# A larger share of a projection's weights split ahead of time, by way of memory

**Profile.** One profiled execution on the slowest core, in us unless ns is written; L12 is line 12 of the kernel. 1 busy time (PEld: TensorE's weight loads), 2 busy tenths in 40 slices (PEclk: granted clock), 3 DMA queues, 4 the chain that ended last, 5 costly groups with the idle time before them and its releaser, 6 DMA issues.

```text
span 2177.6 us, 37662 instructions
## 1 busy us (share of the span) xinstructions
PE 2123.5 (98%) x14180; PEld 1982.0 (91%) x14180; DVE 1545.6 (71%) x1531; ACT 1165.5 (54%) x1461; POOL 37.5 (2%) x56
## 2 busy tenths in 40 slices
PE   7999999999999999999999999899999999999997
PEld 7999998999999999999999999799999999999997
DVE  7757647667766766766777889978665765765766
ACT  5644445545555545555554888765444444544454
POOL 0000000000000000000000012000000000000000
PEclk9999999999999999999999999999999999999999
DMA  6544334466777878778778866255666666666664
GB/s 227 176 125 128 111 111 141 131 210 213 269 271 275 284 265 283 267 277 287 262 283 299 325 239 245 78 192 197 209 198 199 203 196 207 195 202 203 196 206 139
DMA packets 127878, 464.18 MB, mean 213 GB/s; under 512 B 14496, under 2 KB 14880, under 8 KB 127776
## 3 DMA queue, kind: packets, MB, share of 16 engines
q1 hardware_dynamic: 112608, 408.22, 56.4%
q10 hardware_dynamic: 14400, 52.44, 6.1%
q0 software_dynamic: 768, 2.10, 0.5%
HBM read 427.04 MB, written 35.65 MB: 212 GB/s over the span
## 4 chain that ended last, share of the span: by engine, by line
PE 85%; DVE 11%; ACT 2%; issue 1%; DMA 1%; DVEq 0%; SPq 0%; ACTq 0%
PE ps L1267 42%; PE ps L1269 21%; PE ps L1242 4%; PE ps L1244 4%; PE ps L1246 4%; PE ps L1396 3%; DVE rest L1082 2%; PE ps L1338 2%; DVE wlo L742 2%; DVE work L1105 1%; DVE rest L1090 1%; PE ps L1391 1%; ACT whi L355 1%; PE ps L1317 1%; PE ps L1319 1%
## 5 line engine op out<-in xcount | busy, mean ns | idle before, releaser
L742 DVE TENSOR_TENSOR wlo<-raw,whi 128x1024 fp32r<-128x1024 f32 x672 | 818.4, 1223 | 401.6 <-ACT whi L355 384.7
L355 ACT ACTIVATE whi<-raw 128x1024 fp32r<-128x1024 f32 x672 | 708.6, 1057 | 571.4 <-PE ps L1269 497.3
L1267 PE MATMUL ps<-hid,whi 128*128 128x512 f32 x2240 | 734.5, 382 | 1.8 <-DVE hid L1172 1.8
L1267 PE MATMUL ps<-xg,whi 128*128 128x512 f32 x2048 | 671.8, 382 | 0.4 <-ACT sq_part L401 0.4
L1269 PE MATMUL ps<-hid,wlo 128*128 128x256 f32 x2240 | 610.6, 273 | 0.0
L1269 PE MATMUL ps<-xg,wlo 128*128 128x256 f32 x2048 | 558.2, 273 | 0.0
L1267 PEld LDWEIGHTS ps<-hid,whi 128*128 128x128 f32 x2240 | 423.3, 189 | 61.7 <-issue 2.7
L1267 PEld LDWEIGHTS ps<-xg,whi 128*128 128x128 f32 x2048 | 387.1, 189 | 54.5 <-ACT sq_part L401 0.7
L1269 PEld LDWEIGHTS ps<-hid,wlo 128*128 128x128 f32 x2240 | 430.1, 192 | 0.0
L1269 PEld LDWEIGHTS ps<-xg,wlo 128*128 128x128 f32 x2048 | 393.2, 192 | 0.1
L1242 PE MATMUL ps<-xg,whi 128*128 128x256 f32 x768 | 221.7, 289 | 12.1 <-DVE wlo L742 12.1
(11 more groups left out here) (236 smaller groups left out, 2033.2 us busy)
## 6 DMA issues: line engine op xcount, KB each, us to landing
raw<-in_wts SPq DMA_DIRECT2D x704, 512.0 KB, 4.7
pre_raw<-in_pw ACTq DMA_DIRECT2D x32, 512.0 KB, 10.2
pw_hi<-pre_hi ACTq DMA_DIRECT2D x32, 512.0 KB, 6.8
pw_lo<-pre_lo ACTq DMA_DIRECT2D x32, 512.0 KB, 8.4
whi<-pw_hi SPq DMA_DIRECT2D x32, 512.0 KB, 5.2
wlo<-pw_lo SPq DMA_DIRECT2D x32, 512.0 KB, 6.1
x<-in_xt SPq DMA_DIRECT2D x4, 512.0 KB, 8.4
x<-in_xt ACTq DMA_DIRECT2D x4, 512.0 KB, 6.1
```

What stands on the lines that cost most here:

```text
L355: nc.scalar.activation(whi[:, i % SPLIT].rearrange("p a b -> p (a b)"), raw[:, r, HALF * (i % 2):HALF * (i % 2) + HALF], ACT.Copy).then_in ...
L742: tt(wlo[:, i % SPLIT].rearrange("p a b -> p (a b)"), raw[:, i // 2 % RAW, HALF * (i % 2):HALF * (i % 2) + HALF], whi[:, i % SPLIT].rearra ...
L1267: mm(ps[:, 4 * par + n, :], whi[:, r, k, cols], woven_parts(operand[:, kt]), start=(kt == 0), stop=False)
```

**Old kernel.**

| | before |
|---|---|
| time, median of 3 runs | 2178.35 us (2175.86 to 2178.73) |
| profiled execution, its own time / its span | 2179.36 / 2177.6 us |
| PE, DVE, ACT busy, share of the span | 98%, 71%, 54% |
| 740 to 840 us (first MLP): PE, DVE, ACT busy of 100 us | 100.00, 68.51, 51.33; DMA share 0.78, 270 GB/s |
| 1200 to 1240 us (projection): PE, DVE, ACT busy of 40 us | 40.00, 33.97, 34.19; DMA share 0.91, 342 GB/s |
| first and last split product of the projection (L1317) start | 1179.5, 1369.9 us |
| last plain product (L1338) starts | 1376.9 us |
| granted clock, 440 to 1360 us | 0.99 to 1.00 |

**Reference program.**

```python
x = x + sq_relu_mlp(rmsnorm(x, f_norm[0]), f_w1[0], f_w2[0])     # 2048 -> 8192 -> 2048, the first MLP
h = rmsnorm(x, o_norm)
z = h @ pw1 + pw1_b                                              # 2048 -> 4096, the first projection
z = z[..., :2048] * sigmoid(z[..., 2048:])
z = causal_dwconv(z, dw) + dw_b                                  # width 31
z = silu(layernorm(z, ln_g, ln_b))
x = x + (z @ pw2 + pw2_b)
```

**Modification.** Of the projection's four input quarters three instead of two are split aside (`PRE` is 48 parts instead of 32), so a group of the first MLP has one or two aside parts in turn. The projection takes three split halves and half a plain chunk for each g. The third quarter of the normalized input is split as well. The LayerNorm sums, squares and folds move from the upper half of `xg` to the work area.

```diff
-PRE = 2 * KT
+PRE = 3 * KT
+RAW_SKIP = 3 * UNSPLIT // 2
...
-        rest = nc.alloc_sbuf_tensor_at("rest", [P, 6 + BLOCK_TAPS, T], F32, offset=used + 16384)
-        ln_squares, ln_sum, ln_sum_sq, folds = rest[:, 0:4, :], rest[:, 4, :], rest[:, 5, :], rest[:, 6:6 + BLOCK_TAPS, :]
+        rest = nc.alloc_sbuf_tensor_at("rest", [P, 4 + BLOCK_TAPS, T], F32, offset=work_at + 4 * KT * T)
+        sums2 = nc.alloc_sbuf_tensor_at("sums2", [P, 2, T], F32, offset=work_at + 4 * 11392)
+        folds, ln_squares = rest[:, 0:BLOCK_TAPS, :], rest[:, BLOCK_TAPS:4 + BLOCK_TAPS, :]
+        ln_sum, ln_sum_sq = sums2[:, 0, :], sums2[:, 1, :]
...
@@ SyncE @@
-            def pw_chunk(g, r):
-
-                sp.wait_ge(pw_used, 3 * g + 3)
-                for h in range(2):
-                    load_half(4 * G_PW1 + RAW + g, r, h)
+            def pw_chunk(g, c, r, h):
+
+                sp.wait_ge(pw_used, 4 * g + 4)
+                load_half(4 * G_PW1 + RAW + c, r, h)
...
-            with sp.Fori(0, KT // 2 - 1) as i:
-                for g in range(2):
-                    for h in range(2):
-                        sp.wait_ge(pw_used, 6 * i + 3 * g + h + 1)
-                        pw_load(4 * i + 2 * g + h + SPLIT, 2 * g + h)
-                    pw_chunk(2 * i + g, g)
+            def pw_four(i, loads):
+
+                for g in range(4):
+                    for h in range(3):
+                        n = 3 * g + h
+                        if n < loads:
+                            sp.wait_ge(pw_used, 16 * i + 4 * g + h + 1)
+                            pw_load(12 * i + n + SPLIT, n % SPLIT)
+                    pw_chunk(4 * i + g, 2 * i + g // 2, g // 2, g % 2)
...
@@ ScalarE @@
+            def pre_high_parts(q, j):
+
+                for i in ([3 * j // 2] if j % 2 == 0 else [3 * j // 2, 3 * j // 2 + 1]):
+                    pre_high_part(q, i)
+
             def pre_high_part(q, j):
 
-                p, n = j % 2, 8 * q + j
+                p, n = j % 2, 12 * q + j
                 act.wait_ge(pre_low, n + 1)
                 if not isinstance(q, int) or n:
                     act.wait_ge(pre_high, n)
                     pre_store(n - 1, 1 - p)
                 if not isinstance(q, int) or n < PRE - 1:
                     pre_load(n + 1, 1 - p)
-                act.wait_ge(pre_in[p], 16 * (4 * q + j // 2 + 1))
-                act.wait_ge(pre_hi_out[p], 16 * (4 * q + j // 2 + 1))
+                act.wait_ge(pre_in[p], 16 * (6 * q + j // 2 + 1))
+                act.wait_ge(pre_hi_out[p], 16 * (6 * q + j // 2 + 1))
                 copy(pre_hi[p][:], pre_raw[p][:]).then_inc(pre_high, 1)
...
-                        pre_high_part(q, j)
+                        pre_high_parts(q, j)
...
-                        norm_part(e, None if layer or j > 1 else j, x[:, 4 * j:4 * j + 4, :],
+                        norm_part(e, None if layer or j > 2 else j, x[:, 4 * j:4 * j + 4, :],
...
@@ VectorE @@
+            def pre_low_parts(q, j):
+
+                for i in ([3 * j // 2] if j % 2 == 0 else [3 * j // 2, 3 * j // 2 + 1]):
+                    pre_low_part(q, i)
...
-                    norm_part(e, j, gain, j == 0, G, gain == "o_norm" and j > 1, skipped, pre)
+                    norm_part(e, j, gain, j == 0, G, gain == "o_norm" and j > 2, skipped, pre)
...
             for g in range(KT):
                 par = 2 * (g % 2)
+                if g == 1:
+                    for p in range(2):
+                        dve.wait_ge(pre_hi_out[p], 16 * (PRE // 2 + 1))
+                        dve.wait_ge(pre_lo_out[p], 16 * (PRE // 2 + 1))
...
@@ TensorE, pw1_group @@
-                for i in range(2):
-                    r = (2 * g + i) % SPLIT
-                    pe.wait_ge(pw_hi_in[r], 16 * (g // 2 + 1))
-                    pe.wait_ge(pw_lo_in[r], 16 * (g // 2 + 1))
+                for i in range(3):
+                    r, times = (3 * g + i) % SPLIT, (3 * g + i) // SPLIT
+                    pe.wait_ge(pw_hi_in[r], 16 * (times + 1))
+                    pe.wait_ge(pw_lo_in[r], 16 * (times + 1))
...
-                r = g % RAW
-                for h in range(2):
-                    pe.wait_ge(raw_in[2 * r + h], 16 * (2 * G_PW1 + g // 2 + 1))
-                for k in range(8):
-                    kt = 8 + k
+                r, h = g // 2 % RAW, g % 2
+                pe.wait_ge(raw_in[2 * r + h], 16 * (2 * G_PW1 + g // 4 + 1))
+                for k in range(4):
+                    kt = 12 + k
```

More of the change, by code:

```diff
@@ L295, in _ @@
                 sp.wait_ge(pre_lo_out[p], 16 * (PRE // 2 + 1))
-            with sp.Fori(0, KT // 2 - 1) as i:
-                for g in range(2):
-                    for h in range(2):
-                        sp.wait_ge(pw_used, 6 * i + 3 * g + h + 1)
-                        pw_load(4 * i + 2 * g + h + SPLIT, 2 * g + h)
-                    pw_chunk(2 * i + g, g)
-            for g in range(2):
-                pw_chunk(KT - 2 + g, g)
-            with sp.Fori(2 * G_PW1 + KT // 2 + 1, 2 * (G_END - UNSPLIT // 2)) as i:
+            def pw_four(i, loads):
[6 more added lines that the diff above has]
+                    pw_chunk(4 * i + g, 2 * i + g // 2, g // 2, g % 2)
+            with sp.Fori(0, KT // 4 - 1) as i:
+                pw_four(i, 12)
+            pw_four(KT // 4 - 1, 12 - SPLIT)
+            with sp.Fori(2 * G_PW1 + KT // 4 + 1, 2 * G_END - RAW_SKIP) as i:
                 for r in range(RAW):
-                    split_chunk(i, r, 4 * UNSPLIT)
+                    split_chunk(i, r, 2 * UNSPLIT)
             for n, (a, b) in enumerate(OUT_TILES):
@@ L352, in high_part @@
                 r = i // 2 % RAW
-                act.wait_ge(raw_in[i % SPLIT], 16 * (2 * G - skipped + i // 4 + 1))
+                act.wait_ge(raw_in[i % SPLIT], 16 * (2 * G - RAW_SKIP * skipped // UNSPLIT + i // 4 + 1))
                 act.wait_ge(half_free, 8 * (G - skipped) + i + 1)
@@ L608, in mlp @@
                     if layer == 0:
-                        pre_high_part(q, 4 + j)
+                        pre_high_parts(q, 4 + j)
                     split(G, 6, 7, skipped=skipped)
@@ L677, in _ @@
             nc.scalar.activation(flat_small[:, 0:1], eps, ACT.Sqrt)
-            act.wait_ge(pw_used, 3 * KT)
+            act.wait_ge(pw_used, 4 * KT)
             for i in range(2):
@@ L795, in norm_part @@
                 if gain is not None and not unsplit:
-                    hi_parts = e + 1 - (2 if e >= 12 else 0)
+                    hi_parts = e + 1 - (1 if e >= 12 else 0)
                     dve.wait_ge(xg_hi, hi_parts)
@@ L803, in norm_part @@
                     if pre is not None:
-                        pre_low_part(*pre)
+                        pre_low_parts(*pre)
                     split(G, 6, 7, skipped=skipped)
+            def pre_low_parts(q, j):
+                for i in ([3 * j // 2] if j % 2 == 0 else [3 * j // 2, 3 * j // 2 + 1]):
+                    pre_low_part(q, i)
             def pre_low_part(q, j):
-                p, n = j % 2, 8 * q + j
+                p, n = j % 2, 12 * q + j
                 dve.wait_ge(pre_high, n + 1)
-                dve.wait_ge(pre_lo_out[p], 16 * (4 * q + j // 2 + 1))
+                dve.wait_ge(pre_lo_out[p], 16 * (6 * q + j // 2 + 1))
                 tt(pre_lo[p][:], pre_raw[p][:], pre_hi[p][:].bitcast(F32), ALU.subtract).then_inc(pre_low, 1)
@@ L1055, in mlp @@
                     if layer == 0:
-                        pre_low_part(q, j)
+                        pre_low_parts(q, j)
                     split(G, 6, 7, skipped=skipped)
@@ L1122, in _ @@
                 par = 2 * (g % 2)
+                if g == 1:
+                    for p in range(2):
+                        dve.wait_ge(pre_hi_out[p], 16 * (PRE // 2 + 1))
+                        dve.wait_ge(pre_lo_out[p], 16 * (PRE // 2 + 1))
                 if g:
                     add_blocks(g - 1, 1)
-                dve.wait_ge(pw_used, 3 * g + 3)
+                dve.wait_ge(pw_used, 4 * g + 4)
                 tt(halves(total[:, par:par + 2, :]), in_order(ps[:, par:par + 2, 0:T]), halves(by_token(rms[:], 2)),
@@ L1320, in pw1_group @@
                     ins.then_inc(pw_used, 1)
-                r = g % RAW
-                for h in range(2):
-                    pe.wait_ge(raw_in[2 * r + h], 16 * (2 * G_PW1 + g // 2 + 1))
-                for k in range(8):
-                    kt = 8 + k
-                    if g == 0 and k % 4 == 0:
+                r, h = g // 2 % RAW, g % 2
+                pe.wait_ge(raw_in[2 * r + h], 16 * (2 * G_PW1 + g // 4 + 1))
+                for k in range(4):
+                    kt = 12 + k
+                    if g == 0 and k == 0:
                         pe.wait_ge(xg_raw, 9 + kt // 4)
-                    if g == 0 and k == 4:
+                    if g == 0 and k == 2:
                         mean_squares(2, G_PW1)
-                    if g == PIVOT_AT and k == 4:
+                    if g == PIVOT_AT and k == 2:
```

(9 more changed lines are left out.)

**Predicted.** It took the matrix engine to bound the kernel in the first MLP. Its terms, 2178 + 48 + 16 - 5 + 1, sum to 2238 us; it predicted 2236 us, 8 times in 10 between 2202 and 2265.

**After the run.** Change in run time: +4.7%.

The changed kernel takes 2279.84 us (median of 4 runs, 2275.16 to 2287.83) against 2177.58 us for the kernel before (4 runs): ratio 1.0473, 95% interval 1.0458 to 1.0488, so 102 us slower. The profiled execution took 2287.83 us with a span of 2285.9, near the upper end; differences within the trace therefore add up to 2285.9 - 2177.6 = 108.3 us.

The account below looks back on a forecast made before the run.

Parts of the forecast that it names:

- The mechanism: First MLP, every second group: second aside part's load, issued when the first begins behind two stores, holds ScalarE ahead of split 6.
- the stall: First MLP: TensorE waits 4.5 us a pair by today's landing, taken as 3 us; sixteen groups give about 48 us.
- sixteen pairs: First MLP: sixteen groups with two aside parts each stall TensorE 3 us, about 48 us together.
- The projection's start: Last pair falls ahead of the projection; TensorE wants the fifth half near 1194, has it near 1210: about 16 us stall.
- plus 1: Boundary: the further split of the third input quarter lies beside other work, about 1 us.
- The chain: Projection's start: last part waits for its load to about 1194, stores 8.4 us, fifth half's fetch 6.1 us, near 1210.
- The gain: Projection: 128 plain fp32 products become three split ones each, some 0.8 us less TensorE a tile; VectorE bounds it, 5 us.

**Why the change is slower, and where the prediction went wrong.**

**The main cause.** An aside part is 512 KB of the projection's weights, loaded, split and stored during the first MLP. In every second group of that MLP the change puts two aside parts back to back in ScalarE's list. The second part's load is issued when the first begins and lands some 10 us later. ScalarE runs in order, so it stands for 7.2 to 9.1 us ahead of splits that TensorE needs within 7.9 us (three halves of 2.62 us), and TensorE runs dry fifteen times: 68.4 us of waiting. It runs at the slower clock behind all fifteen stalls, and is busy 669.6 us where it was 639.2, which makes another 30. The two are the 98.7 us that the MLP is longer. The work itself is not the cause: with the same parts and bytes and the two parts four halves apart, the kernel took 2186.2 us instead of 2279.8; with one half between them 2234.9; and the kernel before, with nothing added but its parts paired, took 2267.0 instead of 2176.3.

The Trainium skill, "DMA: Bandwidth & Descriptors", section "Queues, rings and completion order", says that the descriptors of one ring are consumed in order. The trace fits it: behind two stores of 512 KB on ScalarE's queue, which land in 7.2 and 9.1 us, the load lands in 10.0, where the weight loads of the same size on SyncE's queue take 4.6. No run has the load without the stores ahead of it, so how much of the 10 us is theirs is not shown.

**The mechanism was right.** The prediction forecast a slower kernel because of the load behind the first part, at the right place and of the right kind, and put the time at 2236 us (its own sum is 2238). It was 2280, above its range to 2265. Two things in the sum were at fault: the stall was mis-sized, and the clock behind it had no term. With 20 us more of stall, 30 of clock and 2.4 less at the projection the sum of 2238 becomes 2286, which is what the profiled execution took (span 2285.9).

**The first mis-sized term: the stall.** By the landing that the load had in the kernel before it worked out 4.5 us a pair, and then took 3 us, on the thought that with fewer weight loads in flight the load would land 1.5 us sooner. It did not: median 10.0 us against 10.2, and in the stretch ahead of one such stall (808.5 to 812.7 us) the DMA engines were at full share and 402 GB/s. ScalarE's own queue, the parts' stores and loads, took 59.6% of the engines' time between 803 and 815 us, against 36.0% around a load of the kernel before (795 to 806 us): its traffic filled what the weight loads left. The measured stall is 4.6 us. The prediction also counted sixteen pairs in the MLP; the sixteenth has no splits behind it. The measured 68 us stand in place of 16 x 3 = 48: 20 us.

**The term that was missing: the clock.** Nothing was set down for what TensorE does after a stall. After one of 5.11 us the granted clock was 0.52 for 3.5 us, which costs about half of that, 1.7 us; behind others it cost up to 3.0. Added up behind the fifteen stalls that is 29.9 us, the 30 us by which TensorE's busy time grew. This is the largest single miss. The Trainium skill, "TensorE: Matmul & The Clock Gate", section "Part 1: The HAM clock gate (the "warmup" mystery)", says that the slow clock is the default state and that activity releases it. The trace agrees: behind the idleness the clock was 0.52, and it was back at 1.00 from 821.8 us, while TensorE worked. Not every stall lowers it: one of 3.76 us, in the kernel with one half between the parts, left it at 1.00.

**The projection's start.** The prediction had 16 us of stall for the projection's fifth stored half, which may be fetched only when the last part is stored, less 5 of gain, plus 1: 12 us net. The trace has 9.6. The chain was as described, but shorter. In the changed kernel the second part's load was issued at 1282.64, the part was copied at 1292.6, its stores landed at 1299.5 (3.9 us for the last of them, where the prediction had 8.4), and the half was there at 1304.8, sooner than the 1308.7 that the prediction's chain gives on the same start. TensorE waited 7.6 us for it. It also waited 2.7 us for the third half, at 1286.4, which the prediction did not have. With the last parts done earlier the kernel took 2176.2 us, 10 us less than with only the pairs set apart, so the parts left there are the cause of this term.

**The gain.** The prediction had 5 us of gain, capped by VectorE's 7.4 us of waiting for TensorE. In the kernel with the pairs apart and no part left at the projection's start, that wait fell to 0.9, and the stretch from VectorE's first tile to its last took 181.1 us in place of 186.0, 4.9 less. So the size was right. But the time was 0.9991 of before (0.9982 to 1.0001): counted from the projection's start, the first tile came 5.1 us later. TensorE had waited 3.3 us for the third stored half, which landed only 10.7 us after its issue, and the slow clock behind that cost 1.7. The change makes the projection's first step need three stored halves where it needed two, and that stall ate the gain. What the kernel would take without it was not measured; by these numbers an estimate is some 5 us less than before.

**What was not tried.** The new place of the LayerNorm sums and folds was not run by itself. It is in the kernel that equals the one before in time, so no cost of it can be seen there. The clock's share was read from the traces and not isolated by a run in which TensorE is kept busy through the stalls. Nor was the second part's load issued earlier with the pair left back to back, or the third stored half fetched sooner.

**What to carry to other kernels.**

When work is inserted in an in-order engine's list, compare the time from the issue of its load to its use with the landing time that the trace already has for that transfer, and the rest with the depth of the ring behind it: doubling the work at one place without moving its load ahead cost 94 us, and spacing the two gave it back. Where a stage begins on data that must first be fetched into buffers still in use, count what its first step needs: one more half there cost 5 us. Take the landing time as measured; do not discount it for traffic that will stop, since other traffic filled the gap here. To a stall of TensorE add what the clock takes afterwards, which was nearly half as much again here (30 us on 68).

**What was not expected of the hardware.**

- A stall of 5.11 us was followed by 3.5 us at a granted clock of 0.52, one of 1.99 us left it at 1.00. Between them the length alone does not decide: 3.76 us left it at 1.00, and 2.68 us was followed by 3.4 us at 0.52. With stalls of 2.3 us on average TensorE's busy time grew by 10 us, the clock having fallen behind five of fifteen; with 4.6 us by 30, behind all fifteen.
- The DMA engines carried 298 GB/s over 700 us at a share of 0.85, 33 GB/s more than before, without one wait of TensorE.
